# Branching ahead of the waits, turning x ahead of the item table, and router weights as the stationary side

**Profile.** One profiled execution on the slowest core, in us unless ns is written; L12 is line 12 of the kernel. 1 busy time (PEld: TensorE's weight loads), 2 busy tenths in 40 slices (PEclk: granted clock), 3 DMA queues, 4 the chain that ended last, 5 costly groups with the idle time before them and its releaser, 6 DMA issues.

```text
span 2297.5 us, 30731 instructions
## 1 busy us (share of the span) xinstructions
PE 2089.9 (91%) x10850; PEld 1749.7 (76%) x10851; DVE 1332.7 (58%) x1461; ACT 1098.5 (48%) x1244; POOL 225.7 (10%) x214
## 2 busy tenths in 40 slices
PE   6988986999999499888959999999999999999996
PEld 5975885888888389667948878878878878788785
DVE  4545553544544353465448765698866577655654
ACT  3442423433434333534227654577755476545543
POOL 2122001000100102310131000001010010000000
PEclk9997997999999689889959999999999999999998
DMA  8120027665663550200429975599975589854852
GB/s 187 60 65 1 1 74 275 210 204 171 200 202 129 101 139 29 65 1 1 175 91 357 323 274 188 172 390 338 387 280 204 197 303 328 301 183 161 289 183 66
DMA packets 237496, 419.51 MB, mean 183 GB/s; under 512 B 30996, under 2 KB 117088, under 8 KB 237408
## 3 DMA queue, kind: packets, MB, share of 16 engines
q1 hardware_dynamic: 231264, 405.73, 52.1%
q0 software_dynamic: 6144, 12.64, 2.4%
HBM read 407.48 MB, written 16.87 MB: 185 GB/s over the span
## 4 chain that ended last, share of the span: by engine, by line
PE 77%; DVE 9%; issue 5%; DMA 4%; ACT 4%; POOL 0%; DVEq 0%; ACTq 0%; SPq 0%; POOLq 0%
PE bank L900 19%; PE bank L901 18%; PE bank L902 18%; PE bank L1319 3%; PE bank L1320 3%; DMA b_e_w<-in_moe_w_dram 3%; DVE b_e_w_lo L2348 2%; PE bank L1086 2%; PE bank L1343 2%; PE bank L1344 2%; PE bank L1077 1%; PE bank L1009 1%; PE bank L1050 1%; ACT b_e_w_hi L1729 1%; PE bank L1068 1%
## 5 line engine op out<-in xcount | busy, mean ns | idle before, releaser
L2348 DVE TENSOR_TENSOR b_e_w_lo<-b_e_w,b_e_w_hi 128x2048 fp32r<-128x2048 f32 (+1 forms) x194 | 405.8, 2109 | 81.8 <-ACT b_e_w_hi L1729 81.3
L1729 ACT ACTIVATE b_e_w_hi<-b_e_w 128x2048 fp32r<-128x2048 f32 (+1 forms) x192 | 339.1, 1770 | 113.4 <-PE bank L902 75.2
L900 PE MATMUL bank<-b_e_w_hi,b_e_xT 128*128 128x512 f32 (+1 forms) x768 | 293.8, 383 | 10.9 <-DVE b_e_part L2383 8.5
L902 PE MATMUL bank<-b_e_w_hi,b_e_xT 128*128 128x512 f32 (+1 forms) x768 | 289.4, 377 | 0.0
L901 PE MATMUL bank<-b_e_w_lo,b_e_xT 128*128 128x512 f32 (+1 forms) x768 | 289.0, 376 | 0.0
L2354 DVE TENSOR_TENSOR b_e_w_lo<-b_e_w,b_e_w_hi 128x2048 fp32r<-128x2048 f32 (+1 forms) x96 | 202.4, 2108 | 47.3 <-ACT b_e_w_hi L1735 47.2
L1735 ACT ACTIVATE b_e_w_hi<-b_e_w 128x2048 fp32r<-128x2048 f32 (+1 forms) x96 | 170.3, 1774 | 81.5 <-PE bank L902 63.5
L900 PE MATMUL bank<-b_w_hi,b_hT_hi 128*128 128x256 f32 (+2 forms) x576 | 180.8, 314 | 2.8 <-DVE b_hT_lo L1854 2.8
L901 PE MATMUL bank<-b_w_lo,b_hT_hi 128*128 128x256 f32 (+2 forms) x576 | 181.0, 314 | 0.0
L900 PEld LDWEIGHTS bank<-b_e_w_hi,b_e_xT 128*128 128x128 f32 x768 | 146.7, 191 | 44.5 <-DVE b_e_w_lo L2348 10.2
L902 PE MATMUL bank<-b_w_hi,b_hT_lo 128*128 128x256 f32 (+2 forms) x576 | 180.2, 313 | 0.0
(11 more groups left out here) (413 smaller groups left out, 4053.8 us busy)
## 6 DMA issues: line engine op xcount, KB each, us to landing
b_e_w<-in_moe_w_dram SPq DMA_DIRECT2D x244, 1024.0 KB, 7.4
b_f_w<-in_ffn_w_dram SPq DMA_DIRECT2D x92, 512.0 KB, 5.0
b_e_w<-in_moe_w_dram SPq DMA_DIRECT2D x48, 512.0 KB, 4.0
b_f_w<-in_ffn_w_dram SPq DMA_DIRECT2D x23, 1024.0 KB, 4.8
b_w_raw<-in_w_in_dram SPq DMA_DIRECT2D x6, 1552.0 KB, 6.6
b_wo_raw<-in_w_out_dram SPq DMA_DIRECT2D x8, 1024.0 KB, 7.3
b_w_raw<-in_w_in_dram SPq DMA_DIRECT2D x4, 1560.0 KB, 8.4
b_w_raw<-in_w_in_dram SPq DMA_DIRECT2D x4, 1536.0 KB, 14.1
```

The lines of the kernel that those rows point to most:

```text
L900: mm(dst, ah, bh, start=start, stop=False)
L902: return mm(dst, al, bh, start=False, stop=stop)
L1729: fn(e_w13_hi[:, q, :, 0:w], e_w13[:, q, :, 0:w], ACT.Copy).then_inc(f_hi, 1)
L2348: tt(e_w13_lo[:, q, :, 0:w], e_w13[:, q, :, 0:w], e_w13_hi[:, q, :, 0:w].bitcast(F32), ALU.subtract).then_inc(f_lo, 1)
```

**Old kernel.**

| what | value |
|---|---|
| median of 3 runs | 2298.19 us (2291.94 to 2304.77) |
| the profiled execution: its own time | 2299.12 us |
| span of its trace | 2297.5 us |
| mean granted TensorE clock | 0.944 |
| PE busy | 2089.9 us (91%) |
| VectorE (DVE) busy | 1332.7 us (58%) |
| ScalarE (ACT) busy | 1098.5 us (48%) |
| GpSimd (POOL) busy | 225.7 us (10%) |
| chain that ended last: PE, DVE, issue, DMA | 77%, 9%, 5%, 4% |

**Task.**

```python
def moe_ffn(h, w_router, w1, w3, w2):
    xt = h.reshape(n_tok, d)
    logits = (xt @ w_router).astype(jnp.float32)      # 512 x 8
    top_v, top_i = lax.top_k(logits, TOP_K)
    gates = jax.nn.softmax(top_v, axis=-1)
    ...                                               # rows sorted by expert
    y_pad = lax.map(expert_block, ...)                # swiglu(xb, w1[e], w3[e], w2[e])
    y_rows = y_pad[dest] * flat_g[order][:, None]
    out = jnp.zeros((n_tok, d), h.dtype).at[tok_sorted].add(y_rows)
```

**Change tried.** The router matmuls swap their sides: the weights (8 columns) are stationary and x moves, so that the logits come out as 8 rows of 512. VectorE copies them to SBUF, TensorE turns them back with four small transposes into bank 1, and VectorE goes on as before. TensorE and ScalarE no longer wait for `dest_ready` before they branch on the layer; in the expert stage they wait for it behind the first `e_turn_x` and `e_heads_x` steps. Scratch tensors `sel` and `sel_v` move to another place, since `e_xT` is now written while they are in use.

```diff
-    sel, s1 = place("sel", [P, NSEG, NSEG], at=o5)
-    sel_v = place("sel_v", [P, NSEG, NSEG], at=s1)[0]
...
+    sel, s1 = place("sel", [P, NSEG, NSEG], at=m6)
+    sel_v, s2 = place("sel_v", [P, NSEG, NSEG], at=s1)
+    logit_rows = place("logit_rows", [NE, SEQ], at=m7)[0]
...
                 def logits(t):
                     pe.wait_ge(xt_hi, 2 * KT + 2 * t + 2)
                     for k in range(KT):
-                        last = mm(bank[2][:, t * NE:(t + 1) * NE], hT_f[:, k, tile[t]], router_sb[:, k, :],
+                        last = mm(bank[2][0:NE, tile[t]], router_sb[:, k, :], hT_f[:, k, tile[t]],
                                   start=k == 0, stop=k == KT - 1)
...
                 last.then_inc(logits_done, 1)
+                pe.wait_ge(logits_out, 1)
+                for t in range(NT):
+                    last = tr(bank[1][:, t * NE:(t + 1) * NE], logit_rows[:, tile[t]], ident[0:NE, 0:NE])
+                last.then_inc(logits_turned, 1)
                 pe.wait_ge(routed, 1)
...
             if do_ffn:
-              pe.wait_ge(dest_ready, 1)
               with pe.If(layer < 1):
...
                   for kk in range(KT // 2):
                       e_turn_x(0, kk)
+                  pe.wait_ge(dest_ready, 1)
                   with pe.Fori(0, MOE_ITEMS) as i:
...
             if do_ffn:
-              act.wait_ge(dest_ready, 1)
               with act.If(layer < 1):
...
                   for kk in range(KT // 2):
                       e_heads_x(0, kk)
+                  act.wait_ge(dest_ready, 1)
                   act.wait_ge(stored, 2 * NT * 16)
...
                 dve.wait_ge(logits_done, 1)
-                rlink(copy(lg[:].rearrange("p t e -> p (t e)"), bank[2][:, 0:NT * NE]))
+                copy(logit_rows[:], bank[2][0:NE, :]).then_inc(logits_out, 1)
+                dve.wait_ge(logits_turned, 1)
+                rlink(copy(lg[:].rearrange("p t e -> p (t e)"), bank[1][:, 0:NT * NE]))
```

More of the change, by code:

```diff
@@ L322, in build_program @@
     assert m15 <= nc.sbuf_usable_end, (m15, nc.sbuf_usable_end)
+    sel, s1 = place("sel", [P, NSEG, NSEG], at=m6)
+    sel_v, s2 = place("sel_v", [P, NSEG, NSEG], at=s1)
+    logit_rows = place("logit_rows", [NE, SEQ], at=m7)[0]
+    assert s2 <= m7
     first_hot = place("first_hot", [P, NT, ITEM], at=m8)[0]
@@ L387, in build_program @@
     e_loaded2 = [sem(f"e_loaded2_{r}") for r in range(2)]
+    logits_out, logits_turned = sem("logits_out"), sem("logits_turned")
     blocks_zero, slot_iota_ready = sem("blocks_zero"), sem("slot_iota_ready")
```

**Predicted.** The prediction took the serial routing chain on VectorE, for which TensorE waits, to bound the changed stretch of about 57 us. Router 2.5 plus way in 4.5 less clock rise 1 gave 6 us gained, so 2292 us, range 2285 to 2300.

**Outcome.** Change in run time: -0.25%.

The changed kernel takes 2289.24 us (median of 20 runs, 2286.35 to 2295.64), the kernel before 2297.08 us beside it (20 runs, 2289.36 to 2304.77). The ratio is 0.9975, with a 95% interval of 0.9966 to 0.9984: 5.7 us faster by the ratio, 3.7 to 7.8 by its interval.

A forecast was written before the change was run, and what follows sets the result against it.

The forecast's parts named there:

- The router half: Router up to the item table: shorter passes, limited by the end of GpSimd's subtractions; 2 to 3 us gained, 0 at half clock.
- The forecast's end of the passes: Router on TensorE: 64 passes and the transposes between them end some 5 us earlier if longer streams hold the clock.
- its 2 us for copy and turning back: Behind the router passes: the extra copy, four small transposes and two hand-overs add about 2 us.
- The price of a router pass: TensorE's router: 144 to 207 ns a pass before; with 128 moving columns 136 ns at full clock, 225 at half.
- The condition that the forecast set: TensorE's router: if longer streams hold the clock, passes and transposes end some 5 us earlier; if not, no earlier.
- a branch of 4 to 5 us: VectorE behind the item table: still branches there, estimated at 4 to 5 us, before three remainders of 0.7 us.
- The first weight loads have slack enough: Start of the expert stage: the first weight loads have slack enough for the way in's gain of 4.5 us.
- A later clock rise: Behind the way in: a later rise of the clock may give back 1 us.
- the way in: From finished item table to first expert product: 12.7 us becomes some 8 us, a gain of 4.5 us.

The follow-up runs named there:

- the router half alone: Against the kernel before: router sides swapped and logits turned back, but TensorE and ScalarE still wait for the item table before branching; ratio 0.9984, 2291.65 us against 2295.49.

**Why the prediction was right in sum, and where its steps missed.**

The forecast was 2292 us (6 us faster), range 2285 to 2300; measured were 2289.24 us, and 5.7 us (3.7 to 7.8) by the ratio. The direction and the size of the sum were right. The main cause of the gain is a shorter serial stretch between the last normed tile and the first expert product: the item table comes 3.6 us sooner, and TensorE's branch, 5.4 us of it, no longer stands behind the table.

- *The router half was put at 2 to 3 us, capped by GpSimd.* Right in its mechanism, a little low in size. With the router half alone the table came 3.6 us sooner (41.8 to 38.2 us from the last normed tile) and the kernel was 3.7 us faster (0.9 to 6.4). TensorE's router passes fell from 12.2 to 7.3 us since the clock stayed at its full level. The forecast's end of the passes, some 5 us sooner, was low (6.4 with the transposes between them), its 2 us for copy and turning back were high (1.2), and the logits arrived 5.2 us sooner. VectorE then lost 1.67 + 4.23 us behind GpSimd's two subtractions, where it had lost 4.24; these ended 3.3 us sooner, and that set the gain. With the subtractions left out of GpSimd both losses were gone, and the table came another 5.9 us sooner. The Trainium skill's page "SBUF — State Buffer", section "SBUF: two separate sides", says that of a VectorE operation with two SBUF inputs and a GpSimd operation that reads SBUF, the one that starts first has a shared port pair for the whole instruction and blocks the other; by that rule the first subtraction blocks one comparison, the second the next, and the trace agrees (1.86 and 4.42 us against 0.19).
- *The price of a router pass was read as 144 ns at full clock with 8 moving columns, and put at 136 ns with 128.* Both were too high. The clock fell in the middle of the 16 passes that were read (0.97 us for the nine ahead of the fall). Both forms take 0.11 us at full clock, and the narrow one 0.21 at half. The condition that the forecast set, that longer streams hold the clock, is therefore the whole gain of the passes and not a part of it.
- *VectorE was given a branch of 4 to 5 us, "from TensorE's 5.42".* Wrong, and this is the step that missed by most. VectorE's first remainder comes 0.70 us behind the table. In the kernel before an idle of 7.4 us stood in that place, but it was a wait for ScalarE, and said nothing of VectorE's branch. The first product so came 4.25 us behind the table, not 8. With the branches alone moved ahead, x turned as late as before, the first product came at 7.3 us instead of 12.7 and the kernel was 4.4 us faster (2.1 to 6.9).
- *"The first weight loads have slack enough."* Wrong for the real gain of 8.5 us. The loads of the first item's second step land 10.6 us behind the table. ScalarE, which split them from 18.2 us on and waited for TensorE there, now waits 6.3 us for them and splits from 12.0 us on. That gives back most of what turning x ahead won: on top of the branches it brings the first product 3.2 us nearer, and the end of the first item 0.8 us. With the first two loads issued ahead of the table, ScalarE waited for neither of them and split from 9.4 us on, and the first item ended 2.6 us sooner, at 99.4 us.
- *A later clock rise was to give back 1 us.* Not seen. The clock rose 4.4 us after the first product instead of 6.1. But the kernel with the router half alone, which has the same code behind the table as the kernel before, showed 3.1, and its first item was 1.6 us shorter. So the difference is taken for scatter between executions. Against that kernel the way in is worth 5.0 us (107.0 to 102.0), against the kernel before 6.6; the time puts it at 3.4 us (0.7 to 6.2) with the router left as it was.

The direction came from the mechanism; that the sum fits to a few tenths is luck in part. Two errors in opposite directions, a branch taken 4 us too long and loads thought to have slack, left the way in near the 3.5 us forecast (4.5 less 1). What stays open: the pair of traces differs by 9.8 us from the last normed tile to the end, the times by 5.7 (3.7 to 7.8). The items behind the first scatter by steps of about 1.6 us between traces of the same code (the sixth item took 105.9 us in the kernel before and 104.3 with the router half alone, the expert stage being the same), and one trace of each kernel cannot settle the rest. Nor is it settled why the kernel without GpSimd's subtractions fell by 10.8 us by the ratios (an estimate of 6 to 15 from the two intervals) where its trace, of its slowest run, accounts for 4 to 6.

**What to carry to other kernels.**

A branch to far code that stands behind the last wait of a serial chain cost its full time here, 5.4 us; put it ahead of the wait, and measure each engine's own branch where it is the last to arrive, not from another engine's. Moving work ahead of a wait gained here only down to the next transfer that was counted from the same event, so look when the loads behind it land before counting the gain. The router's gain ended under another engine's long operation and was capped by the end of that: leaving out GpSimd's two subtractions was worth 10.8 us by the ratios, more than the router change's 3.7. That kernel writes a plain copy in place of the remainder and so computes something else; what it costs to make the remainder on another engine is not shown. Before a price per pass is read from a block, look whether the clock changed inside it.

**What the runs showed of the hardware that was not expected.**

- The granted clock fell to 0.50 while TensorE was busy 12.92 of 13.00 us with matmuls of 8 moving columns, and stayed at 1.00 with 128 moving columns (10.42 of 10.50 us busy). At full clock a pass took 0.11 us in both forms, so the wide form paid only by the clock.
- The same far branch cost TensorE 5.42 us behind the wait; VectorE went from the table over its branch to its first operation in 0.70 us. The Trainium skill's page "Advanced Engine Details and Errata", section "Control Flow Timing", has about 108 ns for a compare-and-branch; TensorE's 5.42 us are far above it, and the measurement decides what this branch costs here.
- Between two back-to-back subtractions of GpSimd, VectorE got one two-source operation through (it waited from 1159.23 us and ended at 1161.09), and the next one (from 1161.13 us) stood for the whole second subtraction.
- The first weight load of 1 MB took 8.0 us from issue to landing (2.57 to 10.61 us behind the table). In the kernel whose load engine branched early it was issued 0.5 us sooner and took 8.4, so that it landed only 0.2 us sooner.
